# Ordered first transfers, fixed banks, finer waits at the boundaries, and a re-laid second-block mixer in a four-layer transformer kernel

## The chip, the cores and the metric

The kernel runs on one core of a Trainium2 chip (trn2). The metric is the device time of one execution in microseconds (us); lower is better. The engines are named as in the profile: PE (TensorE, matrix products), DVE (VectorE), ACT (ScalarE), POOL (GpSimd) and SP (SyncE, which here only issues transfers). Each engine works through its own list of instructions in order; semaphores carry the waits between them.

## The reference

256 tokens of width 1024 go through a first block of two layers (a mixer, attention to a memory of 256 tokens, a gated feed-forward) and a second block of two layers. A layer of the second block is what most of the change touches:

```python
x = x + 0.5 * swiglu_2(rms_norm_2(x, ffn1_norm[l]), ffn1_w1[l], ffn1_w3[l], ffn1_w2[l])
h = rms_norm_2(x, mix_norm[l])
z = h @ w_in[l]
...
y_na = neighborhood_attention(qa, ka, va, na_rpb[l])
...
y_gla = o_gla * jax.nn.silu(gr)
y_mla = mla_attention(c_q, c_kv, k_rope, mla_cq_norm[l], mla_ckv_norm[l], mla_w_uq[l], mla_w_ukv[l],
                      mla_q_norm[l], mla_k_norm[l], cos, sin)
gt = jax.nn.sigmoid(gates.reshape(B, S, N_BRANCH, D))
mixed = (gt[:, :, 0] * (y_na @ w_br_na[l])
         + gt[:, :, 1] * (y_gla @ w_br_gla[l])
         + gt[:, :, 2] * (y_mla @ w_br_mla[l]))
x = x + mixed @ w_out[l]
x = x + 0.5 * swiglu_2(rms_norm_2(x, ffn2_norm[l]), ffn2_w1[l], ffn2_w3[l], ffn2_w2[l])
```

Here `o_gla` is a bidirectional gated linear attention in chunks of 64 tokens, and the latent attention `mla` normalises `c_q` and `c_kv`, multiplies them by `w_uq` and `w_ukv`, and rotates a part of q and the shared key part `k_rope`.

## The kernel before

**Tiles.** The 256 tokens are two tiles (TT) of 128, the width is 8 k-blocks of 128. An activation h that enters a product is turned (PE transposes it through the identity, L1332 for x in `pre_norm`, L578 in `to_T` elsewhere) and split into a high part (ACT, L1350 or L618) and a low part (DVE, L1357 or L634). Weights are split in the same way. Every large product is three matmuls, high by high, low by high and high by low:

```python
pe.matmul(out, x_hi, u.hi[:, k, cols_], start=start, stop=False)
pe.matmul(out, x_hi, u.lo[:, k, cols_], start=False, stop=False)
return pe.matmul(out, x_lo, u.hi[:, k, cols_], start=False, stop=stop)
```

These are L643, L644 and L645, most of them 512 columns wide.

**Weights.** `weight_stream` lists all weights in the order of use as units. SP loads a unit into one of 6 raw slots (L456, RAW_SLOTS), ACT casts it to w_hi (L484, 3 slots), DVE makes w_lo = raw - w_hi (L472). `take()` fetches the next unit for a product and calls `prepare()`, which writes out the load, the cast and the w_lo of the units to come; in attention `trickle` does it in four pieces (PIECES).

**Order.** There is no scheduler: the order on each engine is the order in which this code writes its instructions. `marks()` notes the counts of all semaphores at that point, and a later instruction that waits for such marks waits for all that was written before them. In the second block's mixers, generators of products (`fillers`) are queued and `fill(n)` writes n steps of them between the mixers' dependent steps; a step is one tile by half a unit, 6 matmuls. The counts stand in GLA_FILLS.

**The second block's mixer.** `project` makes z. `neighborhood` runs its attention with products of z's rest as fillers, then queues gates and branch 0. `start_gates` queues one set of gates (sigmoid on ACT, L2301), `start_branch(i)` queues y times its branch weights, times the gate (DVE, L2318), added up in o_buf (POOL, L2328). `gated_linear` computes decays, the products aT (PE L2575, masked by DVE's copies L2588), the states (PE L2610, DVE L2630 and L2633), og (PE L2653 and L2659, norm through POOL L784 and L835, DVE's L2685), and turns og into y. `latent` turns cq and ckv, rotates kr (DVE L2734, then L1581 to L1592), lets POOL copy it to all heads (L2748), multiplies q and kv out (DVE evacuates with L752, L2770, L2771), rotates q, turns q and k and runs the attention. At the end o_buf is turned by halves (`half_of_o`) and multiplied by w_out.

**Boundaries.** A feed-forward ends in `last_down` and `add_half` (DVE adds to x, L1308); the first block's sublayers end in `Sublayer.leave` (DVE L1471 and L1485). Then `pre_norm` turns x tile by tile.

## Time and profile before

| what | value |
|---|---|
| median of three runs | 2252.11 us (2247.29 to 2254.12) |
| the profiled execution's own time | 2257.41 us |
| its span, first to last instruction | 2255.2 us |
| PE busy with matmuls | 2091.5 us (93%) |
| DVE busy | 1259.5 us (56%) |
| ACT busy | 1035.2 us (46%) |
| POOL busy | 142.0 us (6%) |
| mean granted TensorE clock | 0.961 of full speed |
| transfers | 346.11 MB, mean 153 GB/s |

The rows below come from one profiled execution, 5.3 us slower than the median. A busy PE is not PE at its peak: at the lower of its two clocks (1.2 instead of 2.4 GHz) the same matmuls count twice the busy time.

### The profile page before, as it was taken

To read this page: it belongs to the slowest core of one execution; us is meant where nothing else is said; L and a number is where in the kernel's file an instruction comes from. 1 tells how busy PE (TensorE), PEld (TensorE's weight loads), DVE (VectorE), ACT (ScalarE), POOL (GpSimd) and SP (SyncE) were. 2 spreads that over 40 slices of the span, in tenths; PEclk is the share of its full clock that TensorE was granted. 3 is DMA by queue.
4 is the path that set the end of the run, shared out by engine and by line. 5 is a ranking of instruction groups with operands and counts; after the bars stand their busy time and mean duration, and the time that the engine had idled before them with its cause. 6 is when DMAs were issued, how large, how long until landed. Compare 5 with 4: busy or idle time off the path is not lost.

```text
span 2255.2 us, 26837 instructions
## 1 busy us (share of the span) xinstructions
PE 2091.5 (93%) x9932; PEld 1700.8 (75%) x9932; DVE 1259.5 (56%) x1807; ACT 1035.2 (46%) x1619; POOL 142.0 (6%) x148
## 2 busy tenths in 40 slices
PE   5988799999879999999989889999999989988999
PEld 4875688877768878887767677887887767767887
DVE  3656555566655555555655655555445575655554
ACT  3545554455554444445453445444443545444443
POOL 0000000000000000000301200000000311110000
PEclk9988899999989999999989899999999989999999
DMA  7430355554235555554532445555555453424553
GB/s 249 143 123 10 122 175 187 191 167 139 76 116 187 191 186 163 187 192 152 171 116 71 149 131 169 187 187 168 189 190 180 124 183 98 140 94 156 186 191 102
DMA packets 247639, 346.11 MB, mean 153 GB/s; under 512 B 28180, under 2 KB 177496, under 8 KB 247512
## 3 DMA queue, kind: packets, MB, share of 16 engines
q1 hardware_dynamic: 245272, 340.24, 46.6%
q10 hardware_dynamic: 1696, 2.89, 0.4%
q8 instruction: 81, 1.33, 0.2%
q0 software_dynamic: 544, 1.29, 0.2%
q14 instruction: 46, 0.38, 0.0%
HBM read 343.32 MB, written 2.33 MB: 153 GB/s over the span
## 4 chain that ended last, share of the span: by engine, by line
PE 51%; issue 6%; DVE 3%; ACT 2%; POOL 1%; ACTq 0%; DVEq 0%; POOLq 0%
PE bank L643 16%; PE bank L645 15%; PE bank L644 15%; PE bank L1209 1%; DVE w_lo L472 1%; PE bank L578 1%; POOL o_buf L2328 1%; ACT w_hi L484 0%; DVE x L1308 0%; PE bank L2610 0%; PE bank L2653 0%; ACT h_hi L1350 0%; PE bank L2659 0%; PE bank L1068 0%; POOL rs L784 0%
## 5 line engine op out<-in xcount | busy, mean ns | idle before, releaser
L472 DVE TENSOR_TENSOR w_lo<-raw,w_hi 128x2048 fp32r<-128x2048 f32 (+5 forms) x465 | 738.9, 1606 | 424.7 <-ACT w_hi L484 424.3
L643 PE MATMUL bank<-w_hi,h_hi 128*128 128x512 f32 (+4 forms) x1936 | 774.5, 400 | 77.9 <-ACT h_hi L1350 20.4
L644 PE MATMUL bank<-w_lo,h_hi 128*128 128x512 f32 (+4 forms) x1936 | 759.3, 392 | 0.0
L645 PE MATMUL bank<-w_hi,h_lo 128*128 128x512 f32 (+4 forms) x1936 | 759.3, 392 | 0.0
L484 ACT CAST w_hi<-raw 128x2048 fp32r<-128x2048 f32 (+5 forms) x465 | 617.0, 1351 | 272.5 <-PE bank L645 259.2
L643 PEld LDWEIGHTS bank<-w_hi,h_hi 128*128 128x128 f32 x1936 | 375.7, 194 | 162.6 <-issue 37.4
L645 PEld LDWEIGHTS bank<-w_hi,h_lo 128*128 128x128 f32 x1936 | 375.5, 194 | 74.0
L644 PEld LDWEIGHTS bank<-w_lo,h_hi 128*128 128x128 f32 x1936 | 376.4, 194 | 68.2
L643 PE MATMUL bank<-w_hi,ff_hi 128*128 128x512 f32 x528 | 206.1, 390 | 0.0
L645 PE MATMUL bank<-w_hi,ff_lo 128*128 128x512 f32 x528 | 205.5, 389 | 0.0
L644 PE MATMUL bank<-w_lo,ff_hi 128*128 128x512 f32 x528 | 205.4, 389 | 0.0
L1188 ACT ACTIVATE ff_silu<-bank,rs 128x256 f32<-128x256 f32 x132 | 56.3, 474 | 204.9 <-PE bank L645 204.9
L1220 ACT CAST ff_hi<-bank 128x512 fp32r<-128x512 f32 x66 | 38.8, 587 | 227.2 <-PE bank L1209 227.2
L643 PEld LDWEIGHTS bank<-w_hi,ff_hi 128*128 128x128 f32 x528 | 99.1, 188 | 21.0 <-DVE ff_lo L1225 0.2
L645 PEld LDWEIGHTS bank<-w_hi,ff_lo 128*128 128x128 f32 x528 | 99.1, 188 | 20.8
L644 PEld LDWEIGHTS bank<-w_lo,ff_hi 128*128 128x128 f32 x528 | 99.2, 188 | 20.3
L1225 DVE TENSOR_TENSOR ff_lo<-bank,ff_hi 128x512 fp32r<-128x512 f32 x66 | 45.5, 690 | 121.7 <-ACT ff_hi L1220 121.7
L1197 DVE SCALAR_TENSOR_TENSOR ff_hid<-bank,rs,ff_silu 128x256 f32<-128x256 f32 x132 | 58.4, 479 | 93.0 <-ACT ff_silu L1188 93.0
L784 POOL TENSOR_TENSOR rs<-rs,const 128x1 f32<-128x1 f32 (+3 forms) x39 | 39.7, 1018 | 1035.9 <-DVE rs L779 944.5
L1350 ACT ACTIVATE h_hi<-bank,cols 128x128 fp32r<-128x128 f32 x192 | 52.2, 383 | 58.3 <-PE bank L1332 30.7
L1357 DVE SCALAR_TENSOR_TENSOR h_lo<-bank,cols,h_hi 128x128 fp32r<-128x128 f32 x192 | 52.4, 343 | 36.0 <-ACT h_hi L1350 36.0
L767 ACT ACTIVATE z<-bank,rs 128x512 f32<-128x512 f32 (+5 forms) x35 | 21.9, 627 | 92.9 <-PE bank L645 92.8
(266 smaller groups left out, 1624.1 us busy)
## 6 DMA issues: line engine op xcount, KB each, us to landing
raw<-in_ffn_w SPq DMA_DIRECT2D x176, 512.0 KB, 4.6
raw<-in_w_in SPq DMA_DIRECT2D x52, 1024.0 KB, 5.2
raw<-in_ffn_w SPq DMA_DIRECT2D x44, 1024.0 KB, 4.9
raw<-in_ffn_wg SPq DMA_DIRECT2D x44, 512.0 KB, 3.9
raw<-in_ffn_wu SPq DMA_DIRECT2D x44, 512.0 KB, 5.0
raw<-in_ffn_wd SPq DMA_DIRECT2D x22, 1024.0 KB, 4.8
raw<-in_od_w_in SPq DMA_DIRECT2D x12, 1024.0 KB, 5.2
raw<-in_w_out SPq DMA_DIRECT2D x8, 1024.0 KB, 5.0
```

The lines of the kernel that those rows point to most:

```text
L472: dve.tensor_tensor(lo_[:, cs], raw_[:, cs], hi[:, cs].bitcast(F32), ALU.subtract).then_inc(*dve_did.up())
L484: act.copy(hi[:, cs], raw_[:, cs]).then_inc(*act_did.up())
L643: pe.matmul(out, x_hi, u.hi[:, k, cols_], start=start, stop=False)
L644: pe.matmul(out, x_hi, u.lo[:, k, cols_], start=False, stop=False)
L645: return pe.matmul(out, x_lo, u.hi[:, k, cols_], start=False, stop=stop)
L784: pool.tensor_tensor(dst, dst, C("minus_half")[:, 0:n], ALU.pow).then_inc(*pool_did.up())
L1188: act.activation(ff_silu[:, c % 2, tt, :], bank.t[:, 0:FF_CHUNK], ACT.Silu, scale=r(tt)).then_inc(*act_did.up())
L1197: dve.scalar_tensor_tensor(ff_hid[:, c % 2, tt, :], bank.t[:, FF_CHUNK:2 * FF_CHUNK], r(tt), ff_silu[:, c % 2, tt, :], ALU.mult, ALU.mult) ...
L1220: act.copy(ff_hi[:, c % 2, :, :], ps).then_inc(*act_did.up())
L1225: dve.tensor_tensor(ff_lo[:, c % 2, :, :], ps, ff_hi[:, c % 2, :, :].bitcast(F32), ALU.subtract).then_inc(*dve_did.up())
L1350: act.activation(h_hi[:, k0 + b, ts_], bank.t[:, b * P:(b + 1) * P], ACT.Copy, scale=gains[b]).then_inc(*act_did.up())
L1357: dve.scalar_tensor_tensor(h_lo[:, k0 + b, ts_], bank.t[:, b * P:(b + 1) * P], gains[b], h_hi[:, k0 + b, ts_].bitcast(F32), ALU.mult, ALU. ...
```

## The change

1. **Start.** x is issued first, then two weight units, then the rest of the constants (const, vec, posi), two more units, then the data needed later (early, w2_kv, mem), then two units, all from SP. ACT's queue keeps two small transfers, and ACT's function table is loaded by a small copy ahead of its first wait. The two bias tables, which POOL's queue spread at the start, follow the memory attention of layer 0.
2. **Banks.** `out_banks`, `gemm_by_tile` and `pre_norm` begin at a fixed PSUM bank (4, 4 and 0) instead of the next in turn.
3. **Waits at boundaries.** ACT's h_hi and squares in `pre_norm` no longer wait for all of DVE or PE at its beginning; the last unit of a feed-forward is split in four pieces; a product waits for h by k-block.
4. **Second-block mixers.** The gates of branch 0 are queued ahead of the neighborhood attention; those of branch 1 come in two halves, the second between the q and the kv product; GLA_FILLS changes; the states come ahead of aT; cq, ckv and kr (now `latent_turn`) stand ahead of og's products; og lies in `gain` instead of `tmp`; the rotation of q stands ahead of the turning of og (now the closure `turn_linear`), both after the kv product. Branch 2 waits per attention group and goes block by block, and the first half of o is turned between its steps.

```diff
-GLA_FILLS = (4, 8, 16, 4, 8)
+GLA_FILLS = (4, 8, 12, 4)
...
-        units += gates[1] + gemm_units(a["mla_w_uq_2"][l], chunked(MLA_H * MLA_QK))
+        half = len(gates[1]) // 2
+        units += gates[1][:half] + gemm_units(a["mla_w_uq_2"][l], chunked(MLA_H * MLA_QK)) + gates[1][half:]
...
+        def load_first(n):
+            for _ in range(n):
                 load(turn["loaded"])
                 turn["loaded"] += 1
...
-                    if there is not None and (ka == 0 or ka == KD // 2):
+                    if there is not None and (ka == 0 or there(k0 + ka + step) is not there(k0 + ka)):
...
+        def both_tiles(h, k0, u, nk, c, n, pair, there, evac):
+
+            tiles = [tile_steps(tt, h, k0, u, nk, c, n, pair, there, evac) for tt in range(TT)]
+            while True:
+                for steps in tiles:
+                    if next(steps, None) is None:
+                        return
+                    yield True
...
+                    if by_block and c == chunks[0][0]:
+                        yield from both_tiles(h, k0, u, nk, c, n, pair, ready.upto, evac)
+                        k0 += u.shape[0]
+                        continue
...
+            turn["bank"] = 4
...
-            u = take()
+            u = take(pieces=PIECES)
...
+            turn["bank"] = 0
...
-                        act.wait_ge(*start.dve)
...
                 def _(act):
-                    act.wait_ge(*start.pe)
-                    act.wait_ge(*start.dve)
...
+        load_first(2)
+
+        @block.sync
+        def _(sp):
+            sp.dma_start(const[:, FIRST:CONST_N], a["const"][:, FIRST:CONST_N]).then_inc(*more_landed.up(16))
+            sp.dma_start(vec[:, :], a["vec"].partition_broadcast(P)).then_inc(*more_landed.up(16))
...
-            act.dma_start(early[:, :], a["early"]).then_inc(*late_landed.up(16))
+        load_first(2)
+
+        @block.sync
+        def _(sp):
+            sp.dma_start(early[:, :], a["early"]).then_inc(*late_landed.up(16))
...
+                sp.dma_start(w2_kv[:, at_:at_ + HD], a[f"ev_cmp_w2_{m}"][0]).then_inc(*late_landed.up(16))
+            sp.dma_start(gate[:, :, :], a["mem"][0].rearrange("(t p) d -> p t d", p=P)).then_inc(*late_landed.up(16))
+        load_first(RAW_SLOTS - 4)
...
+        def spread_bias(after):
+
+            @block.gpsimd
+            def _(pool):
+                pool.wait_ge(*after)
...
+            act.wait_ge(*pool_did.now())
+            act.activation(small[:, 0:1], rs[:, 31:32], ACT.Copy, scale=1.0).then_inc(*act_did.up())
             act.wait_ge(*landed)
...
+        @block.scalar
+        def _(act):
+            act.wait_ge(*bank.drained)
...
+            turn["bank"] = 4
...
+            if l == 0:
+                spread_bias(attended["o"].act)
...
-            fillers.append(gemm_steps(y_in, 4, chunked(D), mix, ready))
+                if i == 2:
+                    last[tt, c] = pool_did.now()
+            fillers.append(gemm_steps(y_in, 4, chunked(D), mix, ready, isinstance(ready, Ready)))
...
+            start_gates(after)
             attention(groups, flat(o_buf[:, 0, :]), after, lambda i: (4, 3))
             y_there = attended["o"]
-            while fillers:
-                fill()
+            assert len(fillers) == 1
...
                               (("cq", rs[:, 24:26]), ("ckv", rs[:, 26:28])))))
-            start_gates()
             start_branch(0, y_there)
-            start_gates()
+            start_gates(after, chunked(D)[0:1])
...
+            turned = marks()
...
                 @block.tensor
                 def _(pe):
                     pe.wait_ge(*bank.drained)
-                    pe.wait_ge(*before.act)
-                    pe.wait_ge(*before.dve)
                     pe.wait_ge(*before.pool)
...
                 state[(d, nxt)] = slot
+            for d in range(2):
+                for par in range(2):
+                    bank = next_bank()
+                    r0 = par * HD
...
+                    @block.tensor
+                    def _(pe):
+                        pe.wait_ge(*bank.drained)
+                        pe.wait_ge(*turned.act)
+                        pe.wait_ge(*turned.dve)
+                        pe.wait_ge(*turned.pool)
...
+
+            turned_ahead = latent_turn(l, begun)
             before = marks()
             fill(GLA_FILLS[3])
-            og = tmp[:, :, 0:512]
+            og = gain[:, 0, :].rearrange("p (t n) -> p t n", t=TT)
...
-            return to_T(4, lambda b, tt: og[:, tt, b * P:(b + 1) * P], hi_of(y_hi), dst_lo=hi_of(y_lo),
-                        scale=lambda b: cols[:, 1, gc:gc + 1], fills=GLA_FILLS[4])
...
+            gated = marks()
+            return *turned_ahead, lambda: to_T(4, lambda b, tt: og[:, tt, b * P:(b + 1) * P], hi_of(y_hi), dst_lo=hi_of(y_lo),
+                                       scale=lambda b: cols[:, 1, gc:gc + 1], after=gated)
...
+        def latent_turn(l, after):
+
             split = []
-            for m, (name, c, width, dst) in enumerate(both):
+            for name, c, hi_, lo_ in (("cq", ZC["cq"], cq_hi, cq_lo), ("ckv", ZC["ckv"], oT_lo[:, 0:2, :], oT_lo[:, 2:4, :])):
...
+                to_T(2, lambda b, tt: z[:, tt, c + b * P:c + (b + 1) * P], lambda b, n: hi_[:, b:b + n, :],
+                     dst_lo=lambda b, n: lo_[:, b:b + n, :], scale=lambda b: cols[:, 1, gc + b:gc + b + 1], after=after)
                 split.append(marks())
...
+            kr_turned = turn_rope(l, kr.unsqueeze(2), 1, 1, Marks(after.pe, kr_squared, after.dve, after.pool),
+                                  z[:, :, 1344:1472])
...
-                pool.wait_ge(*start.pe)
-                pool.wait_ge(*start.act)
+                pool.wait_ge(*pe_did.now())
+                pool.wait_ge(*act_did.now())
                 pool.wait_ge(*kr_turned)
...
+        def latent(l, split, kr_turned, roped, turn_linear):
...
+            while fillers:
+                fill()
+            gemm(blocks_of(cq_hi, cq_lo, 2), 2, chunked(MLA_H * MLA_QK),
                  to_sbuf(lambda tt, c, n: q[:, tt, c:c + n], rs_of(24)), split[0])
             q_there = marks()
+            q_squares = sq[:, :, 0:MLA_H * MLA_QK].rearrange("p t (h w) -> p t h w", h=MLA_H)
+
...
+                act.wait_ge(*q_there.act)
+                act.wait_ge(*kr_turned)
+                for tt in range(TT):
+                    act.activation(q_squares[:, tt], qv[:, tt], ACT.Square).then_inc(*act_did.up())
+            q_squared = act_did.now()
+            start_gates(split[0], chunked(D)[1:2])
+            while fillers:
+                fill()
...
-            gemm(blocks_of(h2_hi, h2_lo, 2, 2), 2, chunked(both[1][2]), evac_kv, split[1])
+            gemm(blocks_of(oT_lo, oT_lo[:, 2:4, :], 2), 2, chunked(MLA_H * (MLA_NOPE + MLA_V)), evac_kv, split[1])
             kv_there = marks()
+            turn_rope(l, qv[:, :, :, MLA_NOPE:MLA_QK], MLA_H, 0, Marks(q_there.pe, q_squared, q_there.dve, q_there.pool),
+                      kT[:, :, :].rearrange("p (t a) n -> p t (a n)", t=TT))
+            q_turned = marks()
+            linear_there = turn_linear()
             start_branch(1, linear_there)
-            start_gates()
+            start_gates(split[0])
...
             to_T(MLA_H, lambda h, tt: qv[:, tt, h, 0:MLA_NOPE], lambda b, n: qT[:, b:b + n, :],
-                 scale=lambda b: cols[:, 1, gq:gq + 1], after=q_there)
-            turn_rope(qv[:, :, :, MLA_NOPE:MLA_QK], MLA_H, 0, Marks(q_there.pe, q_squared, q_reduced, q_there.pool), sq)
-            q_turned = marks()
+                 scale=lambda b: cols[:, 1, gq:gq + 1], after=q_turned)
+            to_T(MLA_H, lambda h, tt: qv[:, tt, h, MLA_NOPE:MLA_QK], lambda b, n: qT[0:MLA_ROPE, 4 + b:4 + b + n, :],
+                 width=MLA_ROPE, after=q_turned)
...
-            start_branch(2, attended["o"])
-            while fillers:
-                fill()
+            start_branch(2, Ready([attended["outs"][0], attended["o"]], 2))
...
-            latent(l, gated_linear(l))
-            by_half = [Marks(pe_did.now(), act_did.now(), dve_did.now(), mixed[(TT - 1, c)]) for c in (0, 512)]
-            acc = out_banks()
-            for k0, after in zip((0, KD // 2), by_half):
-                groups, steps = half_of_o(k0, after)
+            last.clear()
+            latent(l, *gated_linear(l))
+            o = attended["o"]
+            while (TT - 1, 0) not in last:
+                fill()
+            fill(2)
+            turned = []
+            for k0 in (0, KD // 2):
+                groups, steps = half_of_o(k0, Marks(o.pe, o.act, o.dve, last[TT - 1, k0 * P]))
                 for _ in steps:
                     pass
-                for _ in out_steps(acc, h_in, k0, groups[-1], add_x):
-                    pass
+                turned.append(groups[-1])
+                if k0 == 0:
+                    while fillers:
+                        fill()
+                    acc = out_banks()
+                    products = out_steps(acc, h_in, 0, turned[0], add_x)
+                    for _ in range(4):
+                        next(products)
+            for _ in products:
+                pass
+            for _ in out_steps(acc, h_in, KD // 2, turned[1], add_x):
+                pass
```

How the order moves, at three places. First the head of the program: ahead of it ACT's first rows of before, which issue transfers (const is a table of constants, vec and rows are small vectors, gate holds the memory tokens); SP issued x and then six weight units.

```order
L1504 DMA const<-in_const 128x145
L1505 DMA rows<-in_rows 128x256
...
L1514 DMA const<-in_const 128x1448
L1515 DMA vec<-in_vec 128x520
L1517 DMA posi<-in_positions 128x2x1
L1519 DMA early<-in_early 128x1024
L1521 DMA w_kv<-in_ev_cmp_w_k 128x64 x2
L1521 DMA w_kv<-in_ev_cmp_w_v 128x64
L1522 DMA gate<-in_mem 128x2x1024
```

SP's first rows of the changed kernel; each raw row is one weight unit:

```order
L1524 DMA x<-in_x 128x2x1024
...
L457 DMA raw<-in_ev_w_in 128x4x386
...
L1530 DMA const<-in_const 128x1448
L1531 DMA vec<-in_vec 128x520
L1533 DMA posi<-in_positions 128x2x1
...
L1539 DMA early<-in_early 128x1024
L1541 DMA w_kv<-in_ev_cmp_w_k 128x64 x2
L1541 DMA w_kv<-in_ev_cmp_w_v 128x64
L1542 DMA gate<-in_mem 128x2x1024
```

ACT's later issues have moved to SP, between the weight units: two units stand ahead of const, two between posi and early, two behind gate.

Second, PE at the end of the neighborhood attention, before: L1018 turns the probabilities, L1068 multiplies them by the values, L643 is the first product of the next gates.

```order
L1018 MATMUL bank<-const,probs 128x128 [waits dve_did]
L1018 MATMUL bank<-const,probs 128x128 x3
L1048 UNCONDITIONAL_BRANCH
L1068 MATMUL bank<-o_buf,z 64x256 [waits dve_did,act_did]
L1068 MATMUL bank<-o_buf,z 64x256 x3
L663 UNCONDITIONAL_BRANCH
L643 MATMUL bank<-w_hi,h_hi 128x512 [waits act_did,dve_did]
```

The same place in the changed kernel (L644 to L646 are the three products, L1083 the values):

```order
L644 MATMUL bank<-w_hi,h_hi 128x512 [waits dve_did]
L645 MATMUL bank<-w_lo,h_hi 128x512
L646 MATMUL bank<-w_hi,h_lo 128x512
...
L1063 UNCONDITIONAL_BRANCH
L1083 MATMUL bank<-o_buf,z 64x256 [waits dve_did,act_did]
L1083 MATMUL bank<-o_buf,z 64x256 x3
L664 UNCONDITIONAL_BRANCH
L644 MATMUL bank<-w_hi,h_hi 128x512 [waits dve_did]
```

Seven steps of gate products now stand between the last turned probabilities and the last sums; before, none did.

Third, DVE from the states to y_lo, before:

```order
L2633 SCALAR_TENSOR_TENSOR gain<-gain,stat,bank 64x128 x3
...
L472 TENSOR_TENSOR w_lo<-raw,w_hi 128x2048 [waits act_did]
...
L2672 COPY tmp<-bank 128x512 [waits dve_did,act_did,pool_did,pe_did]
...
L2685 TENSOR_TENSOR tmp<-tmp,z 128x2x512 [waits dve_did,pool_did,act_did,pe_did]
...
L472 TENSOR_TENSOR w_lo<-raw,w_hi 128x1024 [waits act_did]
...
L634 SCALAR_TENSOR_TENSOR y_lo<-bank,cols,y_hi 128x256 [waits act_did]
...
L634 SCALAR_TENSOR_TENSOR h_lo<-bank,cols,h_hi 128x256 [waits act_did]
...
L2734 TENSOR_TENSOR z<-z,vec 128x64 [waits dve_did,pool_did,act_did,pe_did]
```

The same stretch in the changed kernel (L2630 a state, L2663 the copies of aT, L2733 to L1624 a rotation, L2705 and L2718 og, L2820 kv's evacuation):

```order
L2630 SCALAR_TENSOR_TENSOR gain<-gain,stat,bank 64x128 x3
...
L2663 COPY_PREDICATED sq<-const,bank 128x2x128 [waits dve_did,act_did,pool_did,pe_did]
...
L635 SCALAR_TENSOR_TENSOR cq_lo<-bank,cols,cq_hi 128x256 [waits act_did]
...
L2733 TENSOR_TENSOR z<-z,vec 128x64 [waits dve_did,pool_did,act_did,pe_did]
...
L2705 COPY gain<-bank 128x512 [waits dve_did,act_did,pool_did,pe_did]
...
L2718 TENSOR_TENSOR gain<-gain,z 128x1024 [waits dve_did,pool_did,act_did,pe_did]
L470 UNCONDITIONAL_BRANCH
L473 TENSOR_TENSOR w_lo<-raw,w_hi 128x2048 [waits act_did]
...
L2820 TENSOR_SCALAR tmp<-bank,rs 128x2x128 [waits dve_did,act_did,pool_did,pe_did]
...
L2733 TENSOR_TENSOR z<-z,vec 128x4x64 [waits dve_did,pool_did,act_did,pe_did]
...
L635 SCALAR_TENSOR_TENSOR y_lo<-bank,cols,y_hi 128x256 [waits act_did]
```

The copies of aT, the low parts of cq and ckv and the rotation of kr now stand ahead of og; no w_lo stands between the states and the end of og; and y_lo stands behind kv's evacuations and q's rotation.

## Rows read from the trace of the kernel before

**Rows 1.** The page's busy times: share of the span, instructions.

```profile
PE 2091.5 (93%) x9932; PEld 1700.8 (75%) x9932; DVE 1259.5 (56%) x1807; ACT 1035.2 (46%) x1619; POOL 142.0 (6%) x148
```

**Rows 2.** PE's waits, whole run: releaser; us in total, times, longest.

```profile
PE bank L643 <- ACT h_hi L1350: 20.4, 10, 2.7
PE bank L643 <- issue: 17.3, 4, 6.8
...
PE bank L578 <- DVE z L1592: 8.5, 2, 4.3
...
PE bank L643 <- ACT h_hi L615: 6.4, 4, 1.6
...
PE bank L643 <- DVE h_lo L1357: 4.7, 2, 4.5
...
PE bank L643 <- ACT w_hi L484: 2.9, 2, 1.4
...
PE bank L1332 <- DVE x L1485: 2.3, 2, 1.1
PE bank L578 <- POOL o_buf L2328: 2.0, 2, 1.0
```

**Rows 3.** Timeline of the start: start, us, engine, line; idle before, releaser.

```profile
10.40 1.28 ACT L1350 ACT_TABLE_LOAD   x1 [10.40 <-DVE bf_ident L1629]
...
22.08 1.48 ACT L484 CAST w_hi<-raw 128x1544 fp32r<-128x1544 f32 x1 [7.17 <-DMA raw<-in_ev_w_in]
23.59 1.77 DVE L472 TENSOR_TENSOR w_lo<-raw,w_hi 128x1544 fp32r<-128x1544 f32 x1 [8.49 <-ACT w_hi L484]
...
25.50 0.66 PE L643 MATMUL bank<-w_hi,h_hi 128*128 128x386 f32 x1 [14.32 <-DVE w_lo L472]
...
35.62 0.41 PE L643 MATMUL bank<-w_hi,h_hi 128*128 128x386 f32 x1 [2.72 <-ACT h_hi L1350]
```

**Rows 4.** Transfers from 0 to 60 us: 1.5 us slices; issues, count, KB, median landing.

```profile
GB/s 0 120 320 391 421 396 398 348 167 178 179 184 290 356 379 403 391 375 379 377 382 322 174 32 27 5 57 338 207 340 106 126 387 104 192 389 31 266 312 0
...
raw<-in_ev_w_in SPq DMA_DIRECT2D x8, 772.0 KB, 21.3
...
x<-in_x SPq DMA_DIRECT2D x1, 1024.0 KB, 5.8
```

**Rows 5.** Timeline of one boundary, after a feed-forward of the second block.

```profile
1033.28 1.03 PE L1332 MATMUL bank<-const,x 128*128 128x128 f32 x8
1034.79 2.18 ACT L1350 ACTIVATE h_hi<-bank,cols 128x128 fp32r<-128x128 f32 x8 [4.81 <-DVE x L1308]
```

**Rows 6.** Windows: us, PE, PEld, DVE, ACT, POOL busy, PEclk, DMA share, GB/s.

```profile
1034.00:1041.00 7.00, 4.63 (x15) 3.53 (x14) 3.01 (x11) 3.21 (x10) 0.55 (x1) 0.76 0.45 152
...
1272.00:1280.00 8.00, 6.67 (x22) 5.36 (x23) 6.43 (x10) 2.24 (x4) 3.00 (x2) 0.57 0.10 18
```

**Rows 7.** Timeline of PE in the mixer of layer 0: states and og.

```profile
1210.18 4.74 PE L2610 MATMUL bank<-z,gain 64*128 64x256 f32 x24 [1.54 <-DVE sq L2588]
...
1226.16 1.94 PE L2659 MATMUL bank<-kT,qT 128*64 128x256 f32 x12
```

**Rows 8.** Timeline of DVE in the same mixer.

```profile
1207.02 2.75 DVE L2588 COPY_PREDICATED sq<-const,bank 128x256 f32<-128x256 int32 x8 [1.42 <-PE bank L2575]
...
1217.67 1.25 DVE L2633 SCALAR_TENSOR_TENSOR gain<-gain,stat,bank 64x128 f32<-64x128 f32 x4
...
1235.40 1.23 DVE L2685 TENSOR_TENSOR tmp<-tmp,z 128x1024 f32<-128x1024 f32 x1 [1.03 <-POOL tmp L835]
...
1245.02 1.66 DVE L634 SCALAR_TENSOR_TENSOR h_lo<-bank,cols,h_hi 128x256 fp32r<-128x256 f32 x4 [1.79 <-ACT h_hi L618]
...
1269.39 1.26 DVE L2734 TENSOR_TENSOR z<-z,vec 128x256 f32<-128x256 f32 x2
...
1272.65 0.42 DVE L1592 TENSOR_TENSOR z<-sq 128x256 f32<-128x256 f32 x1
```

**Rows 9.** Timeline of POOL at kr's copies.

```profile
1248.33 1.57 POOL L2748 COPY tmp<-z 128x256 f32<-128x256 f32 x2 [13.07 <-DVE z L1592]
```

More of the change, by code:

```diff
@@ L520, in prepare_steps, with prepare @@
                 yield from part(turn["parted"] - 1, pieces)
-        def prepare():
-            for steps in (turn["under way"], prepare_steps()):
+        def prepare(pieces=1):
+            for steps in (turn["under way"], prepare_steps(pieces)):
                 for _ in steps:
@@ L532, in trickle, with take @@
                     next(turn["under way"], None)
-        def take(ahead=True):
+        def take(ahead=True, pieces=1):
             u = units[turn["taken"]]
@@ L545, in take @@
             else:
-                prepare()
+                prepare(pieces)
             turn["taken"] += 1
@@ L2287, in _, with start_gates @@
                 act.activation(dst, src, ACT.Silu).then_inc(*act_did.up())
-        gate_there, gate_used, mixed = {}, {}, {}
-        def start_gates():
-            before = marks()
+        gate_there, gate_used, mixed, last = {}, {}, {}, {}
+        def start_gates(before, chunks=chunked(D)):
             def gates(tt, c, n, bank, full):
@@ L2303, in gates @@
                 bank.drained = gate_there[(tt, c)] = act_did.now()
-            fillers.append(gemm_steps(h_in, KD, chunked(D), gates, before))
+            fillers.append(gemm_steps(h_in, KD, chunks, gates, before))
         def start_branch(i, ready):
@@ L2399, in gated_linear @@
             lowT = kT[0:GLA_RANK + 1, 6:8, :]
-            before = marks()
+            before = begun = marks()
             @block.sync
@@ new lines, in gated_linear, with turn_rope, _ @@
+            return *turned_ahead, lambda: to_T(4, lambda b, tt: og[:, tt, b * P:(b + 1) * P], hi_of(y_hi), dst_lo=hi_of(y_lo),
+                                       scale=lambda b: cols[:, 1, gc:gc + 1], after=gated)
+        def turn_rope(l, v, heads, m, before, work):
+            @block.vector
+            def _(dve):
+                dve.wait_ge(*before.pe)
+                dve.wait_ge(*before.act)
+                dve.wait_ge(*before.dve)
+                dve.wait_ge(*before.pool)
+                for tt in range(TT):
+                    dve.tensor_tensor(v[:, tt], v[:, tt], rgain[:, l * 2 + m, :].unsqueeze(1).broadcast_to(
+                        [P, heads, MLA_ROPE]), ALU.mult).then_inc(*dve_did.up())
+            after = Marks(before.pe, before.act, dve_did.now(), before.pool)
+            rotate(v, heads, MLA_ROPE // 2, C("cos2", (TT,)), C("sin2", (TT,)), work, after)
+            return dve_did.now()
@@ L2714, in _ @@
             @block.scalar
             def _(act):
-                act.wait_ge(*start.pe)
-                act.wait_ge(*start.act)
-                act.wait_ge(*start.dve)
-                act.wait_ge(*start.pool)
+                act.wait_ge(*after.pe)
+                act.wait_ge(*after.act)
+                act.wait_ge(*after.dve)
+                act.wait_ge(*after.pool)
                 for tt in range(TT):
-                    act.activation(sq[:, tt, 0:MLA_ROPE], kr[:, tt, :], ACT.Square,
+                    act.activation(z[:, tt, 1280:1280 + MLA_ROPE], kr[:, tt, :], ACT.Square,
@@ L2722, in _ @@
                                    accum_out=kr_sum[:, tt:tt + 1]).then_inc(*act_did.up())
             kr_squared = act_did.now()
-            def turn_rope(v, heads, m, before, work):
-                @block.vector
-                def _(dve):
-                    dve.wait_ge(*before.pe)
-                    dve.wait_ge(*before.act)
-                    dve.wait_ge(*before.dve)
-                    dve.wait_ge(*before.pool)
-                    for tt in range(TT):
-                        dve.tensor_tensor(v[:, tt], v[:, tt], rgain[:, l * 2 + m, :].unsqueeze(1).broadcast_to(
-                            [P, heads, MLA_ROPE]), ALU.mult).then_inc(*dve_did.up())
-                after = Marks(before.pe, before.act, dve_did.now(), before.pool)
-                rotate(v, heads, MLA_ROPE // 2, C("cos2", (TT,)), C("sin2", (TT,)), work, after)
-                return dve_did.now()
@@ L2877, in latent @@
             bias_free[:] = [attended["o"]] * 4
-            start_branch(2, attended["o"])
-            while fillers:
-                fill()
+            start_branch(2, Ready([attended["outs"][0], attended["o"]], 2))
         def add_x(tt, c, n, bank, full):
```

130 lines of the change are left out of this document (49 added, 81 removed).

## The prediction

> **What bounds the kernel now.** I read the page's busy times first [rows 1]: PE is busy 2091.5 of 2255.2 us. PE's work is nearly the whole time, and the change takes none of it away: the three products of every weight block stay. So it can gain in two ways only: in the 163.7 us in which PE stands idle, and in the stretches in which PE works at its lower clock. The waits of PE over the whole run come next [rows 2]; the reader is to see that no single one is large. I then went to the places where they stand: the start [rows 3, 4], a boundary between two sublayers [rows 5], the clock behind a wait [rows 6], and the second block's mixers [rows 7 to 9].
>
> **The start.** PE's first weight matmul begins at 25.50 [rows 3]. Ahead of it stand DVE's w_lo (23.59, 1.77 us), ahead of that ACT's cast (22.08, 1.48 us), and ahead of that 7.17 us in which ACT waited for the raw weights; so ACT was free at 14.91. x (1024 KB) landed 5.8 us after its issue, the first weights (772 KB each) 21.3, and the transfers moved some 390 KB per us while they ran freely, and 167 to 184 in the slices from 12 to 18 us [rows 4]. The change puts two units right behind x, takes the bias tables away from this stretch, and leaves ACT's queue two small transfers. Two units are 1544 KB, 4 us at 390: they land near 10.5, before ACT can use them. ACT becomes the limit: its table load (1.28 us, at 10.40) now stands before it waits for data, so its h_hi start at about 10.3 instead of 11.68 and ACT is free at 13.5. Cast and w_lo follow: 13.5 + 1.48 + 1.77 + 0.14 = 16.9. Gain 8.6. The second tile's h_hi came late too, since it stands on ACT behind a cast that waited for the third unit; PE lost 2.72 us there [rows 3] and half of a 3.4 us stretch at the low clock behind it (1.6, an estimate by rows 5). With the third unit landing near 15, both go. **12.9** in all; the bounds are 9 (the first units land 4 us later than I say) and 15.
>
> The price of it is that SP issues everything: six issues that ACT did (0.5 to 2 us each in the timeline's ACT queue) now stand ahead of the fifth unit. PE needs that one more than 10 us later, so I take nothing.
> x landed 5.8 us after its issue though some 5 MB more stood on three queues [rows 4], so the place on a queue counts. The Trainium skill ("Trainium Kernel Development and Optimization", Key Constraints) says that transfers issued by SP, ACT and POOL run on the same 16 DMA engines and interleave, and that several issuing engines only save issue time. By it a new order of issue would be worth little, as in rival 3 below, which ends 10 us higher; the row on x speaks against so strict a reading.
>
> **The boundaries.** Each sublayer ends with DVE writing x, then PE transposes x tile by tile, ACT makes h_hi, DVE h_lo, and the next product starts. In [rows 5] the transposes begin at 1033.28, the first bank is ready a quarter of a us later, but ACT's first h_hi starts at 1034.79, after the last of DVE's four additions to x, those of the second tile included. This is the wait for the whole of DVE that the change removes. 1.2 us is gained there, and the same at the two other ends of a feed-forward in the second block: 3.6. At the two feed-forward ends of the first block PE waited for x L1485 as well (2.3 in both [rows 2]); taking the last unit in four pieces lets DVE at the multiplication earlier: 1.65 each, 3.3. One wait for h_lo of 4.5 [rows 2] is DVE doing h_lo behind the old sublayer's work: 2.6. At the two ends of the mixers 0.7 each, and at the small ones 1.6 together. The sum is 12.5 of the 22.4 us that the rows for h_hi (20.4 less the start's 2.72) and h_lo (4.7) hold. What stays is the chain from the transposes through h_hi to the first product, so not all can go: bounds 8 and 18.
>
> **The clock behind them.** From 1034 to 1041 PE's granted clock is 0.76 on the mean [rows 6]: half of the time at 1.2 GHz, the rest at 2.4, after a wait of 2.4 us with only transposes ahead of it. That is 7 x 0.24 = 1.7 us lost behind one boundary; nine boundaries show one or two such stretches, about 16 us in all. Where the gap shrinks to 1.2 us the fall may not come (PE's waits of 1.5 us at the end of the mixers have none behind them, those of 1.8 and more do). The new gaps lie between these. I take half, **8** (bounds 0 and 16).
>
> **The ends of the mixers.** Branch 2's products wait 2 x 1.45 for w_hi L484, the turning of o waits 2 x 1.0 for POOL's sums, and the products behind it 4 x 1.6 for h_hi L615 [rows 2]. The change starts branch 2 block by block, and lays the first half of o's turning between branch 2's own products, so each of these waits has 6 to 12 steps of about 1.36 us ahead of it. All of them go: **11.3**; bounds 8 and 12.
>
> **The middle of the mixers** (from the last neighborhood product to the scores of the latent attention; 140 us a layer). Removed: the wait before the gate products, 6.8 and 6.4 us (13.2 of the 17.3 put down to issue), of which 0.9 stays since seven steps of the gates now stand before the last sums; z L1592 4.2 [rows 2]; and some 8.5 in six smaller ones. That is 18.6 a layer, and with it low clock: from 1272 to 1280, behind the wait for z L1592, the granted clock is 0.57 [rows 6], 3.4 us lost; four such stretches lose 13.6 in all.
> But three waits are new, and each follows from what now stands ahead on DVE.
> A: og's products wait for everything marked after latent_turn, POOL's copies of kr among it. DVE's chain, counted from the first state matmul at 1210.18 [rows 7], is: last state 8.7 later (1218.92), predicated copies 2.75, cq/ckv low parts 1.66, the rotation of kr 1.65 (from the end of h_lo at 1246.68 to POOL's start at 1248.33), POOL's copies 1.57 [rows 8, 9]; 16.3 and some 2.3 for eight handovers make 18.7. PE has 4.7 of states, 2.8 of aT, 2 of transposes, one step, with handovers 12.0. It waits 6.6.
> B: the next filler is the second half of gates[1], whose first w_lo stands on DVE behind the whole og chain. og's products end at 1228.10 and its last multiplication at 1236.63 [rows 7, 8]: 8.5, and w_lo of 2048 columns 2.3 (1.77 for 1544 [rows 3]): 10.8. PE has the q product of about 4.2 in the meantime. It waits 6.5.
> C: turn_linear's y_lo now stands on DVE behind the rotation of q, which took 3.68 from 1269.39 to 1273.07 [rows 8], behind kv's evacuations and w_lo's. Counted from the last kv product ahead of it, y_lo is ready 14 later, PE runs dry after 6.6. It waits 7.4.
> Together 20.5, and, by the same rows on the clock, some 3.4 lost behind each: 30.7, against 32.2 removed. I take **0**. The bounds come from the same rows: if the covers are 3 us longer in A to C than I count, each wait is halved and so is its tail, +8 a layer; if a fourth wait as long as B remains, -8.
>
> **The sum.** 12.9 + 12.5 + 8 + 11.3 + 0 = 44.7. The profiled execution took 2257.4 us, 5.3 above the median of 2252.1: 2257.4 - 44.7 - 5.3 = 2207.4, say **2208**.
>
> **The rivals.**
> 1. *The middle gains as its fills intend*: A to C are mostly covered, 9 us a layer. For it: the fillers are there, only their low parts come late, and DVE is busy about half of that stretch. Against: DVE works its rows in order, and there the whole chains stand ahead of the fillers' w_lo and of y_lo. 2208 - 18 = 2190.
> 2. *The boundaries give only their gaps' difference and the middle loses a little*: the clock falls as before (8 less) and A to C cost 4 a layer more. For: a gap of 1.2 behind idle transposes may be as good as 2.4. 2208 + 16 = 2224.
> 3. *The start moves little*: the transfers share the engines whatever their order, and only the bias tables leave the stretch. The slices from 12 to 18 us [rows 4] moved 1.1 MB at about 180 KB per us, which takes 2.8 us at 390: 3 us gained instead of 12.9, so 2218. Against: the row on x.
> 4. *Slower than before*: DVE is the one queue for states, og, rotation and every w_lo. If PE gets no cover from its fillers in A to C, because their weights are split only behind these chains, each is paid whole: 18.7 + 10.8 + 14 = 43.5 instead of 20.5, and twice the low clock, 10 more: 33 a layer, 66 in all, 2208 + 66 = 2274. It decides from 22 us a layer on. Against: in the order on PE the covers stand before those waits and their weights are split before.
>
> **How the numbers follow.** The forecast, 2200 to 2216, has 0.42; rival 1 0.2; rival 2 0.2; rival 3 0.12; rival 4 0.06. The range reaches from 2186, past rival 1, to 2228, past rival 2; it leaves out rival 4 and the far ends. About 0.3% (6.8 us) is what a measurement of this kernel can tell from no change: all but rival 4 are faster by more, so faster 0.93, same 0.03, slower 0.04.
>
> **What would show it.** In the changed profile: the first weight matmul near 17 us; h_hi waits at boundaries near 1.2 us, and fewer low slices behind them; no wait for h_hi at o's turning; in the mixers a wait of og's products on POOL's copies near 6.6, one of gate products on w_lo near 6.5, and one on y_lo near 7.4. The prediction is wrong if these three are absent (it gains more), if a boundary's gap is taken up by h_lo instead, or if the first cast still waits for its raw weights after 14 us.

## The result and the profile after

The changed kernel takes 2240.52 us in the median of eight runs (2236.48 to 2245.42), the kernel before 2253.52 in runs beside them: a ratio of 0.9941 with a 95% interval of 0.9921 to 0.9962, some 13 us faster. The forecast was 44 us, to 2208. The profiled execution has a span of 2243.5 us against 2255.2, 11.7 less, at a mean granted clock of 0.955 instead of 0.961: the clock got worse, not better.

The start came as forecast. Timeline of the changed kernel, as in [rows 3]:

```profile
1.75 1.28 ACT L1570 ACT_TABLE_LOAD   x1 [1.75 <-issue]
...
12.40 2.90 ACT L485 CAST w_hi<-raw 128x1544 fp32r<-128x1544 f32 x2
...
13.96 3.44 DVE L473 TENSOR_TENSOR w_lo<-raw,w_hi 128x1544 fp32r<-128x1544 f32 x2 [1.21 <-ACT w_hi L485]
15.87 0.66 PE L644 MATMUL bank<-w_hi,h_hi 128*128 128x386 f32 x1 [5.29 <-DVE w_lo L473]
```

ACT's table is loaded at 1.75, its first two casts wait for nothing, and PE's first weight matmul begins at 15.87 instead of 25.50.

The boundary of [rows 5] in the changed kernel, timeline, with the window behind it (columns as in [rows 6]):

```profile
1009.10 1.03 PE L1350 MATMUL bank<-const,x 128*128 128x128 f32 x8
1009.30 0.69 DVE L1325 SCALAR_TENSOR_TENSOR x<-bank,x 128x512 f32<-128x512 f32 x1 [0.46 <-PE bank L646]
1009.52 2.18 ACT L1367 ACTIVATE h_hi<-bank,cols 128x128 fp32r<-128x128 f32 x8 [3.44 <-PE bank L1350]
...
1011.41 0.47 PE L644 MATMUL bank<-w_hi,h_hi 128*128 128x512 f32 x1 [1.27 <-ACT h_hi L1367]
```

```profile
1008.00:1015.00 7.00, 5.72 (x33) 4.71 (x32) 3.85 (x12) 3.55 (x12) 0.55 (x1) 1.00 0.51 166
...
1264.00:1288.00 24.00, 23.63 (x44) 12.11 (x45) 5.69 (x15) 8.19 (x20) 0.00 (x0) 0.51 0.07 25
1209.00:1217.00 8.00, 4.44 (x12) 3.52 (x13) 6.67 (x5) 4.15 (x5) 0.00 (x0) 0.57 0.40 147
```

ACT no longer waits for DVE's last addition, PE waits 1.27, and the clock behind it stays at 1.00 where it was 0.76. Here the changed kernel is 24.2 us ahead (1009.10 against 1033.28 [rows 5]). So the first half of the program gained about what was forecast, and the second half lost half of it again. The second window shows where: 24 us at a clock of 0.51. The third stands around the end of wait B, named below. PE's waits over the whole run, as in [rows 2], name the rest:

```profile
PE bank L644 <- DVE w_lo L473: 24.4, 6, 6.5
PE bank L644 <- issue: 16.3, 4, 6.3
PE bank L644 <- ACT h_hi L1367: 15.4, 13, 1.5
PE bank L2686 <- POOL tmp L2771: 12.3, 2, 6.1
...
PE bank L919 <- DVE w_lo L473: 6.8, 2, 3.4
```

L2686 is og waiting for POOL's copies (A), the longest of the waits for w_lo is that of the gates (B), the longest "issue" is branch 1 behind y_lo (C). The last row, 3.4 us ahead of L919 in each layer, is new: L919 are the score matmuls of the latent attention. They and their counterpart of before, as the view of one line gives them (nanoseconds shortest/median/longest; first and last start in us), before first:

```profile
L904 PE MATMUL bank<-kT,qT x32: 376/416/483, 1286.7 to 1296.4; 128*128 128x256 f32 x16, 64*128 64x256 f32 x16
```

```profile
L919 PE MATMUL bank<-kT,qT x32: 631/700/794, 1264.4 to 1282.2; 128*128 128x256 f32 x16, 64*128 64x256 f32 x16
```

The same 32 matmuls take 18.4 us (the last starts at 1282.2) where they took 10.1. In layer 1 it is the same: from 1974.2 to 1992.0.

### The profile page after: what moved, and what is told of

It is laid out like the page before. It is cut to its first block and busy times, and to the rows that moved or that the text cites. A ratio compares the mean times of both kernels' runs of the same rounds, so it can differ in the third digit from the quotient of the medians.

```text
span 2243.5 us, 26791 instructions
## 1 busy us (share of the span) xinstructions
PE 2103.2 (94%) x9932; PEld 1704.4 (76%) x9932; DVE 1258.7 (56%) x1828; ACT 1043.9 (47%) x1645; POOL 138.6 (6%) x148
## 5 line engine op out<-in xcount | busy, mean ns | idle before, releaser
L644 PE MATMUL bank<-w_hi,h_hi 128*128 128x512 f32 (+3 forms) x1904 | 755.5, 397 | 48.2 <-DVE w_lo L473 24.4
L646 PE MATMUL bank<-w_hi,h_lo 128*128 128x512 f32 (+3 forms) x1904 | 741.6, 390 | 0.0
L645 PE MATMUL bank<-w_lo,h_hi 128*128 128x512 f32 (+3 forms) x1904 | 740.7, 389 | 0.0
L644 PEld LDWEIGHTS bank<-w_hi,h_hi 128*128 128x128 f32 x1904 | 365.9, 192 | 130.7 <-issue 19.9
L646 PEld LDWEIGHTS bank<-w_hi,h_lo 128*128 128x128 f32 x1904 | 364.9, 192 | 71.7
L645 PEld LDWEIGHTS bank<-w_lo,h_hi 128*128 128x128 f32 x1904 | 366.0, 192 | 66.2
L644 PE MATMUL bank<-w_hi,ff_hi 128*128 128x512 f32 x528 | 206.1, 390 | 0.0
L646 PE MATMUL bank<-w_hi,ff_lo 128*128 128x512 f32 x528 | 205.6, 389 | 0.0
L644 PEld LDWEIGHTS bank<-w_hi,ff_hi 128*128 128x128 f32 x528 | 99.1, 188 | 21.0 <-DVE ff_lo L1242 0.6
L646 PEld LDWEIGHTS bank<-w_hi,ff_lo 128*128 128x128 f32 x528 | 99.1, 188 | 20.7
L919 PE MATMUL bank<-kT,qT 64*128 64x256 f32 (+2 forms) x320 | 74.5, 483 | 10.7 <-DVE w_lo L473 6.8
L919 PEld LDWEIGHTS bank<-kT,qT 64*128 64x128 f32 (+1 forms) x320 | 39.4, 238 | 43.8 <-issue 32.1
```

What stands on the lines that cost most here:

```text
L919: mm = pe.matmul(view(i, j)[:, tt, 0:g["n"][tt]], l, r, start=(m == 0 and not masked), stop=(m == len(pairs) - 1), skip_group_check=True)
```

## The experiments

All times are medians beside runs of the kernel before on the same chip; the ratios are to those. A span is that of one profiled execution. Since the clock in the first block's mixer differs from one execution to the next (last section), gains are also counted boundary to boundary: from the first transpose after the second block's first feed-forward (1009.1 us in the changed kernel) to the one behind that layer's mixer, and the same in layer 1.

**1. The rest of the change with the old mixers.** This is the kernel before with every hunk of the change but those on the second block's mixers; in part:

```diff
+        load_first(2)
...
+            turn["bank"] = 0
...
-                        act.wait_ge(*start.dve)
...
-            u = take()
+            u = take(pieces=PIECES)
```

> The start, the fixed banks, the finer waits and the four pieces alone, with the second block's mixers as in the kernel before. Theory (the loss is in the re-laid mixers): by the trace of the changed kernel it is 26 us ahead when the first of these mixers begins, and its boundaries behind that give some 5 more; with the old mixers this stands to the end: about 31 us faster than before, 2222 us (2217 to 2227). Rival (the gains of the start and of the boundaries are given back later whatever the mixers do): about 13 us faster, 2240.

Measured: 2227.25 us, ratio 0.9863 (0.9835 to 0.9890), span 2221.0; just past the theory's range and far from the rival. The loss is in the mixers.

**2. The start alone.** The edit in part:

```diff
+        load_first(2)
...
+        load_first(RAW_SLOTS - 4)
...
+                spread_bias(attended["o"].act)
```

> The ordered first transfers and the early table load alone. Theory: the first weight matmul near 15.9 us, 13.5 us gained by the second column chunk and some 10 of them kept to the end, since waits of the first mixer take a part: 2243 us. Rival: all 13.5 stay, 2240; or the transfers' order matters little, 2250.

Measured: 2242.01 us, ratio 0.9932 (0.9905 to 0.9959), span 2243.3, PE's first weight matmul at 15.60. The start gives 12 to 13 us, and by the spans of runs 1 and 2 the boundaries with their clock give 22.3.

**3. More cover ahead of the scores.**

```diff
                  width=MLA_ROPE, after=k_scaled)
-            fill(2)
+            fill(5)
```

> The changed kernel with five instead of two steps of filler ahead of the latent attention's scores. Theory (a wait of 3.4 us right ahead of the scores lets the clock fall, and the 32 score matmuls then take 18.4 instead of 10.1 us): the wait falls under 1 us, the scores run at the full clock, some 12 us less a layer, about 2217 us (2212 to 2224). Rival (the clock falls there by what the scores or the stretch ahead of them are): the wait goes but the scores still take 18 us, 2234 or more.

Measured: 2224.13 us, ratio 0.9850 (0.9824 to 0.9877). PE's waits from 1180 to 1300 and the scores:

```profile
PE bank L2686 <- POOL tmp L2771: 6.1, 1, 6.1
PE bank L1033 <- DVE probs L1018: 1.9, 1, 1.9
PE bank L919 <- DVE w_lo L473: 1.1, 1, 1.1
```

```profile
L919 PE MATMUL bank<-kT,qT x32: 376/416/483, 1261.1 to 1270.8; 128*128 128x256 f32 x16, 64*128 64x256 f32 x16
```

The wait fell from 3.4 to 1.1 and the scores are back at 10 us, with A to C unchanged; the steps that moved are missed in the attention (1.9 us for probs). The span fell by 24.0, but 4.9 of it came before the mixers (their boundary is at 1004.2 instead of 1009.1) and are not the edit's. Boundary to boundary the mixers are 8.9 and 10.1 us shorter, 19.0, where two layers of 2.3 (wait) and 11.8 (24 us at 0.51) less 1.9 would make 24.4. Some of the rest is a new low stretch: 0.93 on the mean from 1261 to 1285, up to 1.7 us a layer.

**4. Less cover in the kernel before.** The same place, the other way:

```diff
                  width=MLA_ROPE, after=k_scaled)
-            fill(2)
+            fill(0)
```

> The kernel before with no filler steps (instead of two, 2.7 us) between the turned keys and the latent attention's scores; the steps run later. Theory (a wait of some 3 us right ahead of the scores lets the clock fall through all of them): PE waits 3 to 4 us there, the 32 score matmuls take some 18 instead of 10 us, 8 to 12 us more a layer, about 2273 us. Rival (the fall in the changed kernel is due to its other order): the scores still take 10 us, 2258 or less.

Measured: 2273.39 us, ratio 1.0083 (1.0055 to 1.0111). The wait ahead of the scores in layer 0, and the scores:

```profile
PE bank L904 <- DVE kT L595: 2.8, 1, 2.8
```

```profile
L904 PE MATMUL bank<-kT,qT x32: 631/699/794, 1275.9 to 1293.7; 128*128 128x256 f32 x16, 64*128 64x256 f32 x16
```

In layer 1 a wait of 2.2 was followed by a fall over most of the scores. So the fall can be made in the old order too, by taking cover away; that settles it against the rival. It is not shown that the wait alone does it: with the wait, two steps of dense products also left the place right ahead of the scores. (In the changed kernel these two steps are there, and the clock falls behind 3.4.)

**5. Wait A: og's marks ahead of latent_turn.**

```diff
-            turned_ahead = latent_turn(l, begun)
             before = marks()
+            turned_ahead = latent_turn(l, begun)
```

> The changed kernel with the marks for og's products taken ahead of the turning of cq, ckv and kr. Theory (wait A as priced): the wait of og's products, 6.1 us, falls under 1 us and with it 3 us of low clock, some 9 us less a layer, 2222 us (2218 to 2230). Rival (DVE's order holds og's copies back all the same, so the next wait, for the w_lo of the gates, grows by what this one loses): 2238 or more.

Measured: 2230.63 us, ratio 0.9887 (0.9855 to 0.9918). PE's waits from 1170 to 1290:

```profile
PE bank L644 <- DVE w_lo L473: 6.5, 1, 6.5
PE bank L644 <- issue: 6.3, 1, 6.3
PE bank L919 <- DVE w_lo L473: 3.4, 1, 3.4
PE bank L2686 <- DVE sq L2663: 2.3, 1, 2.3
```

A fell to 2.3, not under 1: og then waits for the masked copies of aT, which now stand behind the states. The next waits did not grow. 10 us gained (10.4 boundary to boundary), where I expected 18.

**6. Wait B: the gates' weights split ahead of og's chain.**

```diff
             fill(GLA_FILLS[3])
+            prepare()
             og = gain[:, 0, :].rearrange("p (t n) -> p t n", t=TT)
```

> The changed kernel with the weights of the second half of gates[1] split ahead of og's chain. Theory (wait B as priced): the w_lo stands on DVE while DVE is idle, the wait of 6.5 falls to some 1.5 (the second unit's w_lo still stands behind the chain), and with it 3 us of low clock, 7 to 8 us less a layer, about 2226. Rival (the wait only moves to the second unit): 2237 or more.

Measured: 2242.27 us, ratio 0.9936 (0.9918 to 0.9955), no gain. PE's waits from 1180 to 1300, and POOL's and DVE's timeline there:

```profile
PE bank L2687 <- POOL tmp L2772: 8.0, 1, 8.0
PE bank L644 <- issue: 6.3, 1, 6.3
PE bank L644 <- DVE w_lo L473: 3.9, 1, 3.9
```

```profile
1191.07 2.63 POOL L2772 COPY tmp<-z 128x256 f32<-128x256 f32 x2 [21.15 <-DVE z L1624]
```

```profile
1190.82 2.28 DVE L473 TENSOR_TENSOR w_lo<-raw,w_hi 128x2048 fp32r<-128x2048 f32 x1
```

The w_lo now runs beside POOL's copies, on which og waits, and these take 2.63 us where they took 0.74 in the changed kernel: A grows by 1.9. What is left of B, 3.9, is the second unit. A and B together are 0.7 shorter, but the granted clock from 1189 to 1200 is 0.53 where it was 0.69. Neither theory had the copies.

**7. Wait C: og's turning ahead of q's rotation.**

```diff
             kv_there = marks()
+            linear_there = turn_linear()
             turn_rope(l, qv[:, :, :, MLA_NOPE:MLA_QK], MLA_H, 0, Marks(q_there.pe, q_squared, q_there.dve, q_there.pool),
...
-            linear_there = turn_linear()
```

> The changed kernel with og's turning ahead of q's rotation. Theory (wait C as priced, 3.2 us of rotation ahead of y_lo): the wait of 6.3 falls to 3.1, with a part of the low clock behind it, 4 to 6 us less a layer, about 2231. Rival (the rotation is then late for the turning of q, eight steps later): 2239 or more.

Measured: 2212.47 us, ratio 0.9802 (0.9783 to 0.9821), much better than expected. PE's waits from 1180 to 1300, and the scores:

```profile
PE bank L644 <- issue: 3.2, 1, 3.2
PE bank L579 <- DVE tmp L2891: 2.5, 1, 2.5
PE bank L919 <- DVE w_lo L473: 2.0, 1, 2.0
```

```profile
L919 PE MATMUL bank<-kT,qT x32: 376/416/483, 1260.4 to 1270.1; 128*128 128x256 f32 x16, 64*128 64x256 f32 x16
```

C halved as expected. A wait of 2.5 at the keys' turning is new, and with it the one ahead of the scores fell from 3.4 to 2.0, behind which the clock held (1.00 from 1257 to 1271; the low stretch behind the new wait, 0.66 from 1252 to 1257, was over by then). Boundary to boundary the gain is 27 us; PE is busy 11.6 us less in each mixer, which is mostly the scores and the low stretch behind them.

**8. All four, 9. without the split, 10. the cover shifted.** Run 8 joins the edits of runs 3, 5, 6 and 7; run 9 leaves out that of run 6; run 10 has all, with

```diff
-            fill(3)
+            fill(5)
             gk = col_of[("mla_k", l)] % P
...
-            fill(5)
+            fill(4)
```

> All four: five steps ahead of the scores, the early marks for og, the early split for the gates, og's turning ahead of q's rotation. Theory (the four waits are separate, each with its own fall of the clock): the gains of the single runs add up, some 50 us less than the changed kernel, about 2190 (2182 to 2200). Rival (DVE's one chain hands each gain to the next wait): 2208 or more.

> Three of the four: five steps ahead of the scores, the early marks for og, og's turning ahead of q's rotation; not the early split for the gates. Theory (the early split gains where og does not wait for POOL's copies, which DVE's w_lo slows): without it the wait for the gates' w_lo is 6.5 again instead of 3.9, some 3.5 us a layer with its clock, 2207 us. Rival (the split gains nothing in either setting): 2200.

> All four, with the steps ahead of the keys' turning raised from three to five and those ahead of the scores four instead of five. Theory (the wait of 2.5 us at the keys' turning is DVE's scaling of k, late for want of cover): it goes, with the 3.4 us of low clock behind it, some 3 to 4 us less a layer, 2193. Rival (the attention, with a step less of filler, waits as much longer): 2199 or more.

Measured: 2200.42 us with all four, ratio 0.9750 (0.9734 to 0.9767); 2213.08 without the split, 0.9830 (0.9807 to 0.9853); 2195.91 with the cover shifted, 0.9754 (0.9731 to 0.9777). The single gains do not add up (2190 was expected), since runs 3 and 7 both mend the scores. The split, worth nothing alone, gives 7.1 us boundary to boundary once og does not wait for POOL's copies, as the theory of run 9 had it; the medians, from two chips, are 12.7 apart, but 3.2 of the spans' difference came before the mixers. Between runs 8 and 10 the ratios decide nothing; in the profile of run 10 the wait at the keys' turning is gone, but others remain (from 1175 to 1300):

```profile
PE bank L644 <- DVE w_lo L473: 3.9, 1, 3.9
PE bank L644 <- issue: 3.2, 1, 3.2
PE bank L2687 <- DVE sq L2663: 2.3, 1, 2.3
PE bank L1090 <- DVE gain L1052: 1.8, 1, 1.8
PE bank L919 <- DVE w_lo L473: 1.6, 1, 1.6
```

Both are 2.5% faster than the kernel before, and faster than the changed one.

**11. The ends alone.** Run 1 with branch 2 and the turning of o as in the change:

```diff
-            start_branch(2, attended["o"])
-            while fillers:
-                fill()
+            start_branch(2, Ready([attended["outs"][0], attended["o"]], 2))
...
```

> The start, the banks and the finer waits with the old middle of the mixers, but with the changed ends: branch 2 per attention group and block by block, the first half of o turned between its steps. Theory (the ends give what was forecast, and the loss is in the middle alone): the waits of 1.0 to 1.6 us at the ends go, 5.7 us a layer, 11 us less than with the old ends (2227), about 2216 us (2210 to 2222). Rival (the ends lose too, their products being spread over attention that now lacks filler): 2225 or more.

Measured: 2212.16 us, ratio 0.9789 (0.9753 to 0.9825), span 2212.9, 8.1 under that of run 1; boundary to boundary the mixers are 6.4 and 5.8 us shorter than in run 1, 12.2. From the attention's end to the next feed-forward one wait is left, of 1.3 us, ahead of the feed-forward. The ends gain; so the loss is in the middle alone: of 2243.5 - 2212.9 = 30.6 us of span, 9.0 are lost in the mixer of layer 0 (332.6 against 323.6) and 19.7 in that of layer 1 (333.3 against 313.6). Run 11 has a fall of its own over most of the scores of layer 0 and none in layer 1, so layer 1 is the cleaner comparison.

## Why the prediction was wrong, point by point

**The start**, 12.9: right. (The low stretch that its sum takes from [rows 5] stands in [rows 6].) PE began at 15.87 (16.9 forecast), and alone the start gave 12 of span (2255.2 - 2243.3). Rival 3, with 3 us for the bias tables' leaving and nothing for the order, is out. So is the strict reading that the prediction gave to the Trainium skill ("Trainium Kernel Development and Optimization", Key Constraints), where transfers of several queues interleave on the same engines and several issuing engines only save issue time: with almost everything on SP's queue, in another order, and the bias tables gone from the start, the first product began 9.6 us earlier, and the weight units of 772 KB landed 10.1 us after their issue in the median instead of 21.3 (run 2). What the order, the tables' leaving and ACT's early table load gave each was not run.

**The boundaries and their clock**, 12.5 and 8: the sum is right, the split is not. The waits for h_hi, h_lo, o_buf L1471 and x L1485 summed to 27.3 behind the start and are 16.0 now (0.6 of it h_lo), and two new ones of 1.6 for w_lo stand ahead of the first block's feed-forwards: 8.1 gained, not 12.5. But the clock no longer falls at any of them, not at half: by the spans run 1 is 22.3 ahead of run 2, and outside the second block's mixers, which take 1.1 longer, it is 23.7 faster from x's first transpose to its last boundary. That leaves some 15 for the clock, nearly the 16 that the prediction put on all of these falls. Fixed banks, finer waits and the last unit's four pieces were not run apart.

**The ends**, 11.3: right (run 11). The waits went, and boundary to boundary the two mixers are 12.2 us shorter. The spans show only 8.1, since run 11 stood 4 us behind run 1 before the mixers began (1006.9 against 1002.9); the medians show 15, with wide intervals.

**The middle**, "I take 0": this is the step that failed. A, B and C came out at 6.1, 6.5 and 6.3 where 6.6, 6.5 and 7.4 were forecast, so reading DVE's order held. Behind B the granted clock is 0.57 over 8 us, as in the window that the forecast took its price from; PE, idle there until 1212.56, lost some 2 us in it where 3.4 were put. The two mixers as wholes, boundary to boundary, say what came otherwise (columns as in [rows 6]): the kernel before, the changed kernel, and run 11, which has the old middle and the new ends:

```profile
1033.28:1359.70 326.42, 292.45 (x1390) 233.91 (x1389) 195.68 (x325) 152.56 (x262) 55.82 (x47) 0.93 0.40 130
1739.40:2063.00 323.60, 290.07 (x1389) 231.62 (x1388) 194.82 (x324) 153.13 (x263) 55.58 (x47) 0.94 0.41 131
```

```profile
1009.10:1341.70 332.60, 301.85 (x1390) 239.07 (x1389) 193.96 (x326) 156.00 (x267) 54.43 (x47) 0.90 0.40 127
1718.20:2051.50 333.30, 302.18 (x1389) 239.24 (x1388) 193.05 (x325) 156.72 (x268) 53.62 (x47) 0.90 0.39 127
```

```profile
1006.90:1330.50 323.60, 297.66 (x1390) 236.39 (x1389) 194.75 (x323) 152.74 (x262) 57.45 (x47) 0.92 0.41 131
1707.00:2020.60 313.60, 285.30 (x1390) 228.88 (x1389) 195.00 (x322) 153.37 (x263) 53.69 (x47) 0.96 0.42 135
```

In the changed kernel PE stands idle 30.8 and 31.1 us (the time less PE's busy time) where it stood 34.0 and 33.5 before, but it is busy 9.4 and 12.1 us longer with the same matmuls, at a lower mean clock. Against run 11 it is idle 4.8 and 2.8 us longer and busy 4.2 and 16.9. Most of the loss is clock, not waiting.

Two things were missing. First a fourth wait: ahead of the scores PE has the same two steps as before, and the prediction counted no wait there. DVE's timeline of the changed kernel there, and POOL's:

```profile
1257.83 0.17 DVE L2899 TENSOR_SCALAR rs<-rs 128x8 f32<-128x8 f32 x1 [1.75 <-POOL rs L799]
1257.94 0.69 DVE L2351 TENSOR_TENSOR gate<-bank,gate 128x512 f32<-128x512 f32 x1
1258.54 2.98 DVE L473 TENSOR_TENSOR w_lo<-raw,w_hi 128x512 fp32r<-128x512 f32 x3
1261.45 0.86 DVE L599 TENSOR_SCALAR kT<-bank,cols 128x256 f32<-128x256 f32 x2
1262.24 0.67 DVE L596 COPY kT<-bank 64x512 f32<-64x512 f32 x1
1262.83 1.28 DVE L473 TENSOR_TENSOR w_lo<-raw,w_hi 128x512 fp32r<-128x512 f32 x2
```

```profile
1258.71 1.67 POOL L2361 TENSOR_TENSOR o_buf<-o_buf,gate 128x512 f32<-128x512 f32 x1 [0.92 <-DVE gate L2351]
```

DVE is behind: it scaled k late, waits 1.75 for POOL's power, then does a gate product and three pieces of w_lo (2.98 us beside POOL's addition; the two pieces at 1262.83, without it, take 1.28) ahead of the keys' evacuation, and the scores also wait for the two pieces behind it, which were written before them. Second, the price: I put a fall of the clock at 3.4 us, the loss in the one window I had read, and a fourth wait at 8 a layer. But here the scores did not bring the clock back: 24 us at 0.51, 11.8 us lost, behind a wait of 3.4. With 2.5 more of wait that is 14.3 a layer. Against the old middle the loss was 9.0 in layer 0, where run 11 has a fall of its own, and 19.7 in layer 1: so 14.3 is the largest part; the other 5 us of layer 1 are mostly clock too, and no run takes them apart. Runs 3 and 4 show both directions.

**The rivals**: none of them was this. Rival 4 had the right place, DVE's one queue, but priced it mostly as waits of PE, 23 of 33 us a layer; PE's waits stayed below those of before, and the clock made the loss.

What stays open: what decides below some 3 us. With the old middle (runs 1 and 11) a wait of 1.0 to 1.1 ahead of the scores in layer 0 was followed by a fall over most of them, and 1.2 in layer 1 of run 1 was not; in run 7 waits of 2.0 and 2.2 were not, but one of 2.2 in layer 1 of run 4 was.

## What to carry to other kernels

Price a wait of PE together with what PE runs behind it: in front of dense products a fall of the clock cost some 2 to 3 us here, in front of 32 small score matmuls 12 (with the dense products right behind them, which still ran slow). Cover a wait by counting on the engine that is late, not on the one that waits, and look at every stretch of small matmuls that follows. Of a change that moves many things, read where the trace is ahead and where it falls back before taking any of it out.

## What the hardware showed beyond that

The granted clock stayed at its lower level, 1.2 GHz, through 18 us in which PE was busy with score matmuls (PE 23.63 of 24 us busy in the window), and rose only among the dense products behind them. In the kernel before, the same scores ran at the upper level, 2.4 GHz, from first to last (granted clock 1.00 from 1286 to 1300). And two profiled executions with the same instructions up to the second block's mixers differ in their clock: at the boundary of the second block's first feed-forward the changed kernel stands at 1009.1 and run 1 at 1002.9, and from 138 to 165 us, in the first mixer, their granted clocks are 0.68 and 0.75, the changed kernel first:

```profile
138.00:165.00 27.00, 22.64 (x122) 18.12 (x122) 9.26 (x27) 9.79 (x23) 0.00 (x0) 0.68 0.36 117
```

```profile
138.00:165.00 27.00, 22.09 (x116) 16.84 (x115) 10.52 (x34) 8.54 (x27) 0.00 (x0) 0.75 0.26 88
```

DVE and POOL slow each other, but not alike: POOL's two copies took 0.74 us alone and 2.63 beside a w_lo (run 6), while that w_lo took 2.28, as one does alone (at 1238.77 in the changed kernel); and two pieces of w_lo took 1.28 alone (at 1262.83) and 2.38 beside a POOL addition (at 1251.68).
